# When a decode step's value masks are made, in a hybrid prompt and decode kernel whose order is planned at build time

## The edit

The estimated duration of a group's four masks, which the scheduler uses, goes from 1.0 to 1.6 us, and the masks get an earliest start in estimated time of `kg - 14.0`, where `kg` is 126, 138, 150 and 162 for the four groups. The instructions themselves stay as they were.

```diff
                 op("dve", lambda e, G=G, vmv=vmv: [e.tensor_scalar(out=vmv()[:, s, :], in0=vts.t[:],
                                                                    scalar1=prm_t[:, PO_SEL + 4 * G + s:PO_SEL + 4 * G + s + 1], scalar2=None,
-                                                                   op0=ALU.mult) for s in range(4)], 1.0, [vts.r, prm.r], [vm.r], kg, True)
+                                                                   op0=ALU.mult) for s in range(4)], 1.6, [vts.r, prm.r], [vm.r], kg, True, kg - 14.0)
```

## The computation

```python
S_new = jnp.exp(b_last[:, :, 0, :])[..., None] * S + jnp.einsum(
    'bhsk,bhsv->bhkv', kc * jnp.exp(b_last - b), vc)
out = x + jnp.einsum('blm,md->bld', mix, w_out)
```

## The kernel as it stood

| what | before |
|---|---|
| median of 3 runs | 315.29 us (314.78 to 315.7) |
| profiled execution, its own time | 317.33 us |
| its span, slowest core | 315.8 us |
| spans of the eight cores | 311.4 to 315.8 us |
| TensorE busy | 294.1 us (93%) |
| VectorE busy | 236.6 us (75%) |
| ScalarE busy | 183.9 us (58%) |
| GpSimd busy | 88.0 us (28%) |
| chain that ended last | TensorE 90% of the span |

### Profiler output for the unedited kernel

The page is one execution under the profiler, slowest core; times in us unless marked ns, Lnnn a source line. Parts: engine busy times, 40 slices in busy tenths (PEclk is TensorE's granted clock), DMA queues, the critical chain, the costliest instruction groups (busy, mean ns, idle before and its releaser), DMA issues.

```text
span 315.8 us, 6265 instructions; the slowest of 8 cores (311.4 to 315.8 us)
## 1 busy us (share of the span) xinstructions
PE 294.1 (93%) x1870; PEld 147.5 (47%) x1870; DVE 236.6 (75%) x414; ACT 183.9 (58%) x490; POOL 88.0 (28%) x96
## 2 busy tenths in 40 slices
PE   0399999999999979999999999999999999999991
PEld 0284444455444645644444344545444445554460
DVE  3446674979867679999966597899974837889565
ACT  3618535694774538757536668786428536464245
POOL 2995000123233315222332332113306132101050
PEclk9999899999999999999999999989999999999996
DMA  6999999999125032376998743464573311102445
GB/s 162 204 165 163 166 163 170 290 177 202 67 52 185 30 108 95 94 179 144 194 220 243 241 118 113 159 196 35 135 181 136 101 66 66 36 17 66 130 166 208
DMA packets 39873, 44.57 MB, mean 141 GB/s; under 512 B 20952, under 2 KB 29920, under 8 KB 39456
## 3 DMA queue, kind: packets, MB, share of 16 engines
q1 hardware_dynamic: 34800, 32.06, 37.9%
q0 software_dynamic: 4752, 11.77, 21.7%
q10 hardware_dynamic: 288, 0.35, 0.3%
HBM read 38.16 MB, written 10.95 MB: 156 GB/s over the span
## 4 chain that ended last, share of the span: by engine, by line
PE 90%; issue 2%; DVE 2%; DMA 2%; ACT 2%; DVEq 0%; ACTq 0%
PE ps L673 45%; PE ps L683 17%; PE ps L886 8%; PE ps L841 7%; DMA idp_sb<-idp 2%; PE ps L649 2%; PE ps L669 2%; PE ps L1083 2%; PE ps L935 1%; PE ps L797 1%; PE ps L770 1%; PE ps L772 1%; DVE hT L651 1%; PE ps L1238 1%; PE ps L897 1%
## 5 line engine op out<-in xcount | busy, mean ns | idle before, releaser
L673 PE MATMUL ps<-hT,w_in_bf 128*128 128x512 bf16 x656 | 152.6, 385 | 0.2 <-DVE X L692 0.2
L673 PEld LDWEIGHTS ps<-hT,w_in_bf 128*128 128x128 bf16 x656 | 63.7, 99 | 73.3 <-issue 11.0
L703 POOL TENSOR_TENSOR X<-X,fg_sb 128x1024 f32<-128x1024 f32 x14 | 33.9, 2420 | 83.4 <-ACT xs L603 42.9
L660 ACT ACTIVATE f<-ps 128x512 f32<-128x512 f32 (+1 forms) x34 | 19.8, 585 | 39.8 <-PE ps L673 21.4
L603 ACT ACTIVATE xs<-X 128x1024 bf16<-128x1024 f32 x29 | 30.5, 1051 | 20.4 <-DVE X L692 17.5
L683 PE MATMUL ps<-w_out_bf,mixC 128*128 128x512 bf16 (+1 forms) x136 | 35.3, 367 | 0.0
L683 PE MATMUL ps<-w_out_bf,mixG 128*128 128x512 bf16 (+1 forms) x136 | 33.2, 367 | 0.0
L692 DVE TENSOR_TENSOR X<-ps,X 128x512 f32<-128x512 f32 x28 | 19.1, 687 | 18.4 <-PE ps L683 17.8
L886 PE MATMUL ps<-w_v_bf,hT 128*128 128x512 bf16 x128 | 29.5, 379 | 0.0
L841 PE MATMUL ps<-w_in_bf,hT 128*128 128x512 bf16 x96 | 22.7, 379 | 0.0
L661 ACT ACTIVATE f<-f 128x512 f32<-128x512 f32 (+1 forms) x34 | 20.9, 618 | 1.7
(11 more groups left out here) (196 smaller groups left out, 456.2 us busy)
## 6 DMA issues: line engine op xcount, KB each, us to landing
X<-x_all SPq DMA_DIRECT2D x23, 512.0 KB, 5.6
y<-X SPq DMA_DIRECT2D x14, 512.0 KB, 2.9
w_in_bf<-w_in_l POOLq DMA_DIRECT2D x24, 256.0 KB, 21.3
w_out_bf<-w_out_l POOLq DMA_DIRECT2D x2, 1024.0 KB, 51.1
X<-gla_in SPq DMA_DIRECT2D x8, 256.0 KB, 4.7
gla_s<-X SPq DMA_DIRECT2D x8, 256.0 KB, 4.5
w_v_bf<-w_v_l POOLq DMA_DIRECT2D x1, 1024.0 KB, 23.0
X<-x_all POOLq DMA_DIRECT2D x2, 512.0 KB, 37.6
```

The lines of the kernel that those rows point to most:

```text
L660: op("act", lambda e: e.activation(out=f.t[:, 0:W], in_=bank.t[:, 0:W], func=AF.Exp, scale=-1.0), dur, [bank.r], [f.r], key, fill)
L673: op("pe", lambda e: [e.matmul(out=bank.t[:], lhsT=w_in_bf[:, c, kc, :], rhs=hT.t[:, kc, :], start=(kc == 0), stop=(kc == KC - 1)) for kc ...
L703: op("pool", lambda e: e.tensor_tensor(out=xb.t[:], in0=xb.t[:], in1=fgb.t[:], op=ALU.mult), 2.4, [xb.r, fgb.r], [xb.r], key + 2, fill)
```

## Expected

TensorE sets the time, with 90% of the span in the chain of waits; minus 1.7 us for the wait for the keys plus about 0.5 us lost again gives 315.3 - 1.2 = 314.1 us, range 311.8 to 317.0 us.

## On the chip

Faster: a run takes 0.96% less time than it did.

The changed kernel takes 312.22 us (median of 5 runs, 311.88 to 312.89) against 315.29 us before: 3.07 us less, ratio 0.9904 with a 95% interval of 0.9883 to 0.9924. In the profiled execution of the kernel before, cores 0 to 3 had a lower granted clock already between 20 and 70 us, ahead of anything that the change touches, and again near 208 us, so I compare stretches and not whole spans.

The account below looks back on a forecast made before the run.

Parts of the forecast that it names:

- Main cause: VectorE's early masks delay the decode keys; TensorE's 1.7 us wait for them should go whole once masks move behind.
- the keys come earlier by more than the 1.7 us: Scan no longer behind 4.30 us of masks, nor keys behind 1.85 us, so TensorE's 1.7 us stall should go whole.
- plus about 0.5 us: Moved masks land where VectorE is full, 10.00 of 10.00 us from 150 to 160; about 0.5 us of gain lost.
- loads could start sooner: Masks stop holding four of six X buffers so early, so state and prompt loads can start sooner; no size given.
- 1.85 to 2.15 us a group: VectorE's time for each moved mask group, landing in the later stretch where VectorE is already full.

## Afterwards

### Why the prediction was right in direction and too small

The forecast was 314.1 us, from 1.7 us gained and about 0.5 us lost again; measured were 312.22 us, 3.07 us less than the 315.29 us before. The gain was over twice the forecast of 1.2 us, and the time lies near the lower end of the range.

**Main cause, forecast and shown.** In the kernel before, VectorE made two groups of decode masks ahead of the scan of the decode gates and a third ahead of the decode keys, and TensorE stood for 1.7 us until the keys came. With those masks moved behind the keys on VectorE alone, everything else left as before, the wait was gone and the kernel took 313.18 us, 2.11 us less. With a wait of 1.5 us put back into the changed kernel at the same place, it took 313.59 us, 1.37 us more than the changed kernel. Between the decode gates and the end TensorE had no other wait over 0.4 us, so a wait there goes nearly whole into the time.

**A step that came out by luck: "the keys come earlier by more than the 1.7 us".** With the masks moved alone the keys came about 1.8 us earlier, as forecast. In the changed kernel they came only 0.57 us earlier. The wait went whole there because the new planned order also put 2.2 us of other TensorE work ahead of the matmul on the keys. The forecast did not reckon with a new order on TensorE.

**The step that failed: "plus about 0.5 us" for the masks in a full VectorE.** Two of the three later groups landed where VectorE was busy for 10.00 of 10 us (140 to 150) and 9.12 of 10 us (150 to 160), and no cost shows: after the change TensorE has no wait for data between 100 and 240 us on the profiled core. VectorE's busy share was no measure of what TensorE waits for. A loss of this kind did come where the masks were moved only behind the keys: a new wait of 0.4 us, soon afterwards.

**The term left out: the order that follows from the buffers.** The forecast said that loads could start sooner and gave it no price. In the changed kernel the masks no longer hold four of six shared buffers early, and the loads of the second to fourth decode state begin 14 to 17 us earlier. Moving the masks alone, without freeing the buffers, lacked 0.96 us to the changed kernel. With the buffers claimed early again and the masks late, the kernel took 313.65 us, 1.43 us more than the changed kernel. So about 1 us goes with the buffers and the order that the scheduler makes from them, and the two were not separated. In all these traces the profile puts none of TensorE's waits from the decode gates on down to a load or to one of the six buffers. The 1.35 us between the traces with the masks moved alone and with the whole change (204.04 and 202.69 us from the decode gates to the last matmul) are 0.59 us of short waits for VectorE and 0.76 us of busy time of the same matmuls in another order; that earlier loads as such gave anything isn't shown.

**The other term left out: the clock behind the wait.** In the kernel before, 35 of 88 core spans had a mean clock under 0.99 and took 313.0 us on average against 311.8; where the trace shows it, on two of eight cores, the granted clock fell to the lower level within some 2 us behind the wait's end and cost 1.5 to 1.7 us on that core. The time is that of the slowest core. With the masks moved alone, the slowest core's median span fell from 313.7 to 311.6 us, 2.1 us, but the mean span of cores at the higher clock only from 311.8 to 310.4, 1.4 us, which is the wait of 1.7 us less the new one of 0.4; the difference of about 0.7 us I put down to the clock, as an estimate. That this clock fall comes from the wait is argued from its place, and from its absence in all 280 core spans of the changed kernel and the five variants; it isn't shown. The variant with a wait of 1.5 us put back had no such fall, so the wait's length (1.7 against 1.5 us) or what runs ahead of it may matter, and this stays open.

**The price of a mask group was misread.** The forecast took 1.85 to 2.15 us a group. Left alone, four masks take 1.11 to 1.14 us. One of the first eight took 2455 ns, while GpSimd was multiplying; when the masks were moved away, the scan stood there in its place and took 2.47 us instead of 0.41. So moving 6.15 us of masks brought the keys forward by only 1.78 us. For the sum it did not matter: the wait was 1.7 us, and 1.78 us were just enough to remove it.

**The estimate.** Raising the scheduler's estimate alone, 1.0 to 1.6 us, gave 313.27 us, since it pushed one group behind the scan and the wait shrank to 0.4 us. The earliest start alone gave 312.32 us, the whole gain. Together they do no more than the start does.

### What to carry to other kernels

Where one engine has a single wait in a long busy stretch, look at what stands in the queue of the engine that it waits for: work that is wanted much later costs there even if that engine has time to spare on average. An operation made too early also holds its buffer from then on, and where the order is planned, a changed estimate or start changes every engine's order behind it: here about 1 us beside the 2.11 us of the queue went with buffers and order together, and it is to be looked for in TensorE's order as much as in its waits. And where the time is that of the slowest of many cores, look at every core's clock behind a wait, not at one core's trace.

### What the runs showed of the hardware that was not expected

- Behind a short wait of TensorE its clock fell on some cores and not on others. TensorE waited 1.7 us and was then busy for over 1 us; after that the granted clock of core 7 was 0.57 over the 4 us from 110 us on, and the eight matmuls of L841 there took 2.93 us instead of 1.89. Six cores of the same profile kept the clock behind the same wait. 35 of 88 core spans of that program, and 39 of 128 in a later set, show the lower mean clock, the others not. That the wait is the reason isn't shown.
- VectorE's scan, an operation of 0.41 us, took 2.47 us while GpSimd ran a multiplication of 2.35 us that had started 0.16 us earlier, and one mask took 2455 ns, not 348, in the same situation. In the kernel before, GpSimd was at this:

```profile
107.52 2.49 POOL L703 TENSOR_TENSOR X<-X,fg_sb 128x1024 f32<-128x1024 f32 x1 [8.35 <-ACT xs L603]
110.24 1.36 POOL L707 TENSOR_SCALAR X<-X,st 128x1024 f32<-128x1024 f32 x1 [0.23 <-POOL X L703]
```

  The Trainium skill, in "SBUF — State Buffer", section "Who interferes with whom", says that a VectorE instruction with two SBUF inputs contends with a GpSimd instruction that reads SBUF, and that one in a 2-port perf mode contends with GpSimd too, over a shared pair of ports; whoever issues first gets the pair for the whole instruction. For GpSimd's multiplication the traces agree: with the masks moved, the scan begins 0.16 us behind GpSimd's start and ends 0.28 us behind its end, and in the changed kernel, where the scan starts at 107.23 us and GpSimd's multiplication (105.09 us, 2.35 us long) ends at 107.44, it takes 0.49 us and so ends 0.28 us behind it again. For GpSimd's second operation above they do not: by the recorded starts it began some 0.1 us ahead of the scan on all eight cores, and the scan still took only 0.41 us, while GpSimd's operation took 1.36 us against 1.12 us with the masks moved. Whether the recorded starts give the order of issue so finely isn't shown.
